# Adding the experts' rows into three rows per token in memory, in place of storing six

**Profiler page.** The page is one execution under the profiler, slowest core; times in us unless marked ns, Lnnn a source line. Parts: engine busy times, 40 slices in busy tenths (PEclk is TensorE's granted clock), DMA queues, the critical chain, the costliest instruction groups (busy, mean ns, idle before and its releaser), DMA issues.

```text
span 1094.8 us, 17860 instructions
## 1 busy us (share of the span) xinstructions
PE 907.2 (83%) x7242; PEld 489.3 (45%) x7242; DVE 361.8 (33%) x899; ACT 219.2 (20%) x457; POOL 141.3 (13%) x144
## 2 busy tenths in 40 slices
PE   4799999889998999989998869695959778685755
PEld 1464454558886864554543424242424233231222
DVE  1105486866554653533221202021111121100117
ACT  2212544323240412301111101011111010100102
POOL 0001005412160200010011101010111110100000
PEclk8898999998999999989999989898989898887978
DMA  9982550000414035423989999999999999999946
GB/s 371 392 313 77 192 196 3 0 2 3 123 30 139 4 122 245 186 106 122 410 346 423 424 417 418 399 421 386 405 402 403 376 421 381 417 380 382 361 177 263
DMA packets 47924, 291.24 MB, mean 266 GB/s; under 512 B 11456, under 2 KB 13632, under 8 KB 27216
## 3 DMA queue, kind: packets, MB, share of 16 engines
q1 hardware_dynamic: 38048, 270.75, 61.5%
q0 software_dynamic: 9792, 19.32, 4.7%
HBM read 284.89 MB, written 21.27 MB: 280 GB/s over the span
## 4 chain that ended last, share of the span: by engine, by line
PE 58%; DMA 31%; DVE 8%; issue 1%; ACT 1%; SPq 1%; DVEq 0%; POOLq 0%; ACTq 0%
PE ps L1744 53%; DMA arena<-in_w 26%; PE ps L1747 5%; DMA arena<-expert_rows 2%; DMA arena<-in_w_in 2%; DMA arena<-in_w_ada 1%; DVE arena L1193 1%; DVE arena L1422 1%; DVE arena L447 1%; DVE arena L1459 0%; DVE arena L1283 0%; DVE early L1266 0%; DMA expert_rows<-arena 0%; DVE arena L1725 0%; DVE arena L1282 0%
## 5 line engine op out<-in xcount | busy, mean ns | idle before, releaser
L1744 PE MATMUL ps<-arena 64*64 64x32 f32 (+9 forms) x5906 | 709.7, 390 | 134.1 <-DMA arena<-in_w 107.6
L1744 PEld LDWEIGHTS ps<-arena 64*64 64x64 f32 (+4 forms) x5906 | 345.1, 151 | 438.4 <-issue 372.9
L1525 DVE TENSOR_TENSOR arena<-arena,ps 128x256 f32<-128x256 f32 x36 | 15.2, 421 | 345.4 <-ACT arena L1047 345.4
L1047 ACT ACTIVATE arena<-ps 128x256 f32<-128x256 f32 x36 | 13.8, 383 | 358.9 <-PE ps L1744 358.9
L1747 PEld LDWEIGHTS ps<-const,arena 128*128 128x128 f32 x486 | 60.6, 169 | 46.1 <-issue 39.5
L1747 PE MATMUL ps<-const,arena 128*128 128x128 f32 x486 | 77.4, 289 | 2.4 <-DVE arena L1166 0.9
L710 POOL DMA_INDIRECT expert_rows<-modrow,arena x16 | 16.6, 1035 | 254.4 <-DVE arena L1665 191.3
L710 POOL DMA_INDIRECT expert_rows<-arena x17 | 17.6, 1034 | 237.3 <-DVE arena L1665 196.8
L1193 DVE SCALAR_TENSOR_TENSOR arena<-ps,col,arena 128x127 f32<-128x127 f32 (+1 forms) x60 | 24.9, 414 | 64.3 <-ACT arena L816 62.4
L1744 PE MATMUL ps<-arena,const 128*128 128x384 f32 (+4 forms) x144 | 32.6, 362 | 15.1 <-DMA arena<-expert_rows 14.3
L1744 PE MATMUL ps<-arena,small 128*32 128x512 f32 x192 | 27.1, 654 | 16.5 <-DMA arena<-in_w_ada 16.5
(11 more groups left out here) (232 smaller groups left out, 632.7 us busy)
## 6 DMA issues: line engine op xcount, KB each, us to landing
arena<-in_w SPq DMA_DIRECT2D x64, 2048.0 KB, 22.0
arena<-in_wd SPq DMA_DIRECT2D x64, 1024.0 KB, 21.8
arena<-in_w_ada SPq DMA_DIRECT2D x24, 1024.0 KB, 7.6
arena<-expert_rows SPq DMA_DIRECT2D x6, 1536.0 KB, 15.0
arena<-in_w_in SPq DMA_DIRECT2D x3, 2048.0 KB, 20.6
arena<-in_w_out SPq DMA_DIRECT2D x8, 512.0 KB, 6.2
arena<-mod_scratch SPq DMA_DIRECT2D x8, 512.0 KB, 8.8
arena<-in_w_in SPq DMA_DIRECT2D x1, 3072.0 KB, 23.2
```

What stands on the lines that cost most here:

```text
L1047: act.activation(sgl[n % 2], ps[:, 2 + n % 2, 0:FF], ACT.Silu).then_inc(sem("sg"), 1)
L1525: dve.tensor_tensor(hid[n % 2], sgl[n % 2], ps[:, 2 + n % 2, FF:2 * FF], ALU.mult).then_inc(sem("hid"), 1)
L1744: return pe.matmul(out, lhsT, rhs, start=start, stop=stop, skip_group_check=True)
```

**Starting point.**

- median of 3: 1099.2 us (1097.52 to 1099.36)
- profiled execution, its own time: 1096.64 us
- its span in the trace: 1094.8 us
- TensorE / VectorE / ScalarE / GpSimd busy: 83% / 33% / 20% / 13% of the span
- mean granted TensorE clock: 0.918
- moved by DMA: 291.24 MB, mean 266 GB/s
- queue of the plain loads (q1): 270.75 MB, 61.5% of 16 engines' span
- queue of GpSimd's gathers and scatters (q0): 19.32 MB, 4.7%

**Reference program.**

```python
def moe(h, p):
    x2 = h.reshape(-1, h.shape[-1])
    n = x2.shape[0]
    scores = jax.nn.sigmoid((x2 @ p['router_w']).astype(f32))
    ...
    _, eidx = lax.top_k(jnp.where(emask > 0, biased, -jnp.inf), TOP_K)
    wsel = jnp.take_along_axis(scores, eidx, axis=-1)
    wsel = wsel / jnp.sum(wsel, axis=-1, keepdims=True) * ROUTED_SCALE
    gates = jnp.sum(jax.nn.one_hot(eidx, N_EXPERTS, dtype=f32) * wsel[..., None], axis=-2).astype(h.dtype)

    def expert(acc, e):
        wg, wu, wd, ge = e
        y = (jax.nn.silu(x2 @ wg) * (x2 @ wu)) @ wd
        return acc + ge[:, None] * y, None

    routed, _ = lax.scan(expert, jnp.zeros_like(x2), (p['expert_wg'], p['expert_wu'], p['expert_wd'], gates.T))
    shared = (jax.nn.silu(x2 @ p['shared_wg']) * (x2 @ p['shared_wu'])) @ p['shared_wd']
    return (routed + shared).reshape(h.shape)

# in trunk_layer:
    x = x + gt_f * rmsnorm(moe(h, p), p['g_post_ffn'])
```

**Modification.**

`expert_rows` with six rows a token becomes `token_rows` with three: row `i*384 + token`, where `i` is the expert's place in its unit. The scatter adds to what stands there, and each scatter waits until the one before has landed. The tensor is set to zero once by a transfer that GpSimd issues in the mixer, beside that of the overflow lists. At the end nine reads of 512 KB replace six of 1.5 MB, and three additions a token tile replace six.

```diff
--- before.py
+++ after.py
@@ -39,6 +39,7 @@
 N_PAIR = (N_MID - N_TRIPLE) // 2
 N_UNIT = N_SINGLE + N_TRIPLE + N_PAIR
 N_LIST = T * E_N
+PART = 3
 NONE, MADE = 4096.0, 448
 NSLOT = 5
 
@@ -426,7 +427,7 @@
         expert_at = rk(454, E_N, 1).bitcast(I32)
         pdif = rk(518, 192).rearrange("p (t e) -> p t e", t=TT)
         vals = rk(840, 48).rearrange("p (t s w) -> p t s w", t=TT, s=N_STATIC)
-        yk_d = nc.dram_tensor("expert_rows", [T * TOP_K, D], F32).ap()
+        yk_d = nc.dram_tensor("token_rows", [PART * T, D], F32).ap()
         list_d = nc.dram_tensor("slot_lists", [N_LIST, 4], I32).ap()
 
         def cc(at, n=1):
@@ -599,10 +600,9 @@
             sp.wait_ge(sem("dn_ps"), N_STEP)
             sp.wait_ge(sem("scat"), 1)
             for t in range(TT):
-                src = yk_d[t * P * TOP_K:(t + 1) * P * TOP_K, :].rearrange("(p k) n -> p (k n)", k=TOP_K)
-                for hf in range(2):
-                    n = slice(hf * TOP_K * D // 2, (hf + 1) * TOP_K * D // 2)
-                    sp.dma_start(yk[t][:, n], src[:, n]).then_inc(sem(f"d_big{2 * t + hf}"), 16)
+                for r in range(PART):
+                    sp.dma_start(yk[t][:, r * D:(r + 1) * D], yk_d[r * T + t * P:r * T + (t + 1) * P, :]
+                                 ).then_inc(sem(f"d_big{2 * t + r // 2}"), 16)
             for t in range(TT):
                 for i, n in enumerate(PARTS):
                     sp.wait_ge(sem("fin"), 2 * t + i + 1)
@@ -670,6 +670,8 @@
             pool.wait_ge(sem("mod_st"), 128)
 
             pool.dma_start(list_d, A["c_list"]).then_inc(sem("d_list"), 16)
+            pool.dma_start(yk_d.rearrange("(p r) n -> p (r n)", p=P), A["c_zero"].partition_broadcast(P)
+                           ).then_inc(sem("d_list"), 16)
 
             def then(ins, n):
                 ins.then_inc(sem("gpre"), 1)
@@ -693,7 +695,7 @@
             pool.wait_ge(sem("zero"), 6)
             pool.wait_ge(sem("d_h2"), 48)
             pool.wait_ge(sem("slist"), 2)
-            last_token, last_row = T - 1, T * TOP_K - 1
+            last_token, last_row = T - 1, PART * T - 1
 
             def gather(n):
                 if n >= 4:
@@ -707,10 +709,12 @@
             def scatter(n):
                 pool.wait_ge(sem("yv"), STEP_OF[n] + 1)
                 pool.wait_ge(sem("ya"), STEP_OF[n] + 1)
+                if n:
+                    pool.wait_ge(sem(f"d_sc{(n - 1) % 2}"), 16 * ((n + 1) // 2))
                 pool.indirect_dma_start(out=yk_d,
                                         out_offset=bass.IndirectOffsetOnAxis(ap=unit_list(n)[:, 0:1], axis=0),
                                         in_=yb[n % 2], in_offset=None, bounds_check=last_row,
-                                        oob_is_err=False).then_inc(sem(f"d_sc{n % 2}"), 16)
+                                        oob_is_err=False, compute_op=ALU.add).then_inc(sem(f"d_sc{n % 2}"), 16)
 
             gather(0)
             gather(1)
@@ -720,6 +724,7 @@
             pool.memset(xg[3], 0.0).then_inc(sem("zero"), 1)
             pool.wait_ge(sem("zero"), 7)
             gather(3)
+            pool.wait_ge(sem("d_list"), 32)
             scatter(0)
             for n in range(1, N_UNIT):
                 if n + 3 < N_UNIT:
@@ -730,17 +735,17 @@
             for i in range(2):
                 pool.wait_ge(sem(f"d_sc{i}"), 16 * ((N_UNIT + 1 - i) // 2))
             with pool.If(flag > 0):
-                pool.wait_ge(sem("d_list"), 16)
+                pool.wait_ge(sem("d_list"), 32)
                 pool.wait_ge(sem("dve_over"), 4 + 5 * TT + 1)
                 for k in range(TT * TOP_K):
                     pool.indirect_dma_start(out=list_d,
                                             out_offset=bass.IndirectOffsetOnAxis(ap=desti[:, k:k + 1], axis=0),
                                             in_=rec[:, k, :], in_offset=None, bounds_check=N_LIST - 1,
                                             oob_is_err=False).then_inc(sem("d_list"), 16)
-                pool.wait_ge(sem("d_list"), 16 * (TT * TOP_K + 1))
+                pool.wait_ge(sem("d_list"), 16 * (TT * TOP_K + 2))
                 pool.dma_start(olist, list_d.rearrange("(b p e) w -> p b e w", b=3, p=P)
                                ).then_inc(sem("d_list"), 16)
-                pool.wait_ge(sem("d_list"), 16 * (TT * TOP_K + 2))
+                pool.wait_ge(sem("d_list"), 16 * (TT * TOP_K + 3))
                 for b in range(3):
                     with pool.Fori(0, E_N) as e:
                         n = e + b * E_N
@@ -752,12 +757,12 @@
                         pool.indirect_dma_start(out=xg[0], out_offset=None, in_=h2_d,
                                                 in_offset=bass.IndirectOffsetOnAxis(ap=ix[:, 1:2], axis=0),
                                                 bounds_check=last_token, oob_is_err=False).then_inc(sem("d_ovx"), 16)
-                        pool.wait_ge(sem("d_list"), 16 * (TT * TOP_K + 2))
+                        pool.wait_ge(sem("d_list"), 16 * (TT * TOP_K + 3))
                         pool.wait_ge(sem("over"), n * 11 + 10)
                         pool.sem_inc(sem("go"), 1)
                         pool.indirect_dma_start(out=yk_d, out_offset=bass.IndirectOffsetOnAxis(ap=ix[:, 0:1], axis=0),
                                                 in_=yb[0], in_offset=None, bounds_check=last_row,
-                                                oob_is_err=False).then_inc(sem("d_ovx"), 16)
+                                                oob_is_err=False, compute_op=ALU.add).then_inc(sem("d_ovx"), 16)
                         pool.wait_ge(sem("d_ovx"), (n + 1) * 32)
                         pool.sem_inc(sem("over"), 1)
             pool.sem_inc(sem("scat"), 1)
@@ -1602,7 +1607,7 @@
             dve.wait_ge(sem("slist"), 1)
             made = ps[:, 1, 0:4 * N_STATIC].rearrange("p (s w) -> p s w", w=4)
             own(dve.tensor_scalar(tcnt, made[:, :, 3], -float(BIG), float(BIG), ALU.mult, ALU.add))
-            dve.tensor_tensor(slist[:, :, 0:2], made[:, :, 0:2], wide(tcnt, 2), ALU.add)
+            dve.tensor_tensor(slist[:, :, 0:2], wide(made[:, :, 1], 2), wide(tcnt, 2), ALU.add)
             dve.tensor_copy(slist[:, :, 2].bitcast(F32), made[:, :, 2]).then_inc(sem("slist"), 1)
 
             dve.wait_ge(sem("rank"), 1)
@@ -1661,7 +1666,8 @@
                 at = UNITS[m][1]
                 for i, (o, w) in enumerate(slots(at)):
                     c = MADE + 12 * (m % 4) + 3 * i
-                    dve.tensor_scalar(lists[o:o + w, m, 0:2], ps[o:o + w, 7, c:c + 2], NONE, None, ALU.add)
+                    dve.tensor_scalar(lists[o:o + w, m, 0:1], ps[o:o + w, 7, c + 1:c + 2], NONE + T * i, None, ALU.add)
+                    dve.tensor_scalar(lists[o:o + w, m, 1:2], ps[o:o + w, 7, c + 1:c + 2], NONE, None, ALU.add)
                     ins = dve.tensor_copy(lists[o:o + w, m, 2:3].bitcast(F32), ps[o:o + w, 7, c + 2:c + 3])
                 ins.then_inc(sem("slist"), 1)
 
@@ -1713,9 +1719,9 @@
 
             def total(t, ks):
                 for k in ks:
-                    dve.wait_ge(sem(f"d_big{2 * t + 2 * k // TOP_K}"), 16 * (3 * KC // NRING + 1))
+                    dve.wait_ge(sem(f"d_big{2 * t + k // 2}"), 16 * (3 * KC // NRING + 2 - k // 2))
                     ins = dve.tensor_tensor(ysh[:, t, DV], ysh[:, t, DV], yk[t][:, k * D:k * D + 640], ALU.add)
-                    own(ins) if k < TOP_K - 1 else tell(ins, "moe")
+                    own(ins) if k < PART - 1 else tell(ins, "moe")
 
             def final(t):
                 s = min(t, 1)
@@ -1726,12 +1732,11 @@
                                                  in1=Gf[:, s, n], op0=ALU.mult, op1=ALU.mult))
                     tell(dve.tensor_tensor(res[:, t, n], res[:, t, n], ysh[:, t, n], ALU.add), "fin")
 
-            total(0, range(TOP_K))
-            total(1, range(3))
+            total(0, range(PART))
+            total(1, range(PART))
             dve.wait_ge(sem("d_mb"), 144 + 32)
             final(0)
-            total(1, range(3, TOP_K))
-            total(2, range(TOP_K))
+            total(2, range(PART))
             final(1)
             final(2)
 
@@ -2479,9 +2484,9 @@
             pe.wait_ge(sem("ya"), N_STEP)
             for t in range(TT):
                 mm(ps[:, t, 0:D - 640], ident, ysh[:, t, PV], True, False)
-                for k in range(TOP_K):
-                    pe.wait_ge(sem(f"d_big{2 * t + 2 * k // TOP_K}"), 16 * (3 * KC // NRING + 1))
-                    ins = mm(ps[:, t, 0:D - 640], ident, yk[t][:, k * D + 640:(k + 1) * D], False, k == TOP_K - 1)
+                for k in range(PART):
+                    pe.wait_ge(sem(f"d_big{2 * t + k // 2}"), 16 * (3 * KC // NRING + 2 - k // 2))
+                    ins = mm(ps[:, t, 0:D - 640], ident, yk[t][:, k * D + 640:(k + 1) * D], False, k == PART - 1)
                 ins.then_inc(sem("rows_ps"), 1)
 
 
@@ -2536,7 +2541,7 @@
     a["shared_wd"] = f["shared_wd"][0].reshape(P, 2 * D)
```

(3 more changed lines are left out.)

**Outcome.** Slower: a run takes 2.9% more time than it did.

The kernel after takes 1130.66 us (median of 4, 1127.37 to 1131.8) and the kernel before 1099.28 us beside it: a ratio of 1.0288, with a 95% interval of 1.0265 to 1.0311. It is 31 us slower. The profiled span is 1128.4 us, where it was 1094.8.

The account below looks back on a forecast made before the run. The prediction took the DMA engines as the bound from about 550 to 1045 us, then the read-back of the experts' rows. Its terms, -9.5 + 19 + 1, about +10 us, gave 1109; it predicted 1108 us, between 1087 and 1128.

Parts of the forecast that it names:

- The read-back at the end: After the last scatter: reads fall from 9.4 to 4.7 MB and additions from three to one, gaining about 9.5 us net.
- cost for the last scatter: At the end: waiting for the scatter before and reading as well as writing adds about 3 us to its 3.1.
- The engine time of the adding: In the DMA-bound experts' stretch: adding must also read 9.4 MB of destination rows, about 24 us of all engines.
- the rival that the reads would overlap with the writes: Adding scatters take hardly more engine time than plain ones: about 1089 us; faster by over 0.2% was given 0.33.
- How much of it lengthens the weight stream: In the experts' stretch: 19 of 24 us count, since some falls in small gaps and last scatters stand behind the loads.
- The waits in series: Between scatters: landing takes perhaps 15 us against 16 a unit, so only runs of single experts stall, 1 us.
- Setting the rows to zero: In the mixer, where DMA engines have room: setting 4.7 MB to zero costs nothing.

Follow-up runs that it names:

- run 8: Not a run's label: "run" is a verb here, of the last scatter's rows moving 8 at a time in the order even for gathers alone, 1101.19 us.

**Why the prediction was wrong.**

The forecast was 1108 us, in a range of 1087 to 1128 (its sum, 9.5 us less at the end and 19 and 1 more in the experts' part, gives 1109); measured were 1130.7. The direction was right. The main cause of the slower time is the adding: with plain scatters in place of adding ones, and all else of the change left in (the sum over a token's experts is then missing), the kernel took 1091.4 us, 39.3 less.

- **The read-back at the end: right.** The forecast had about 9.5 us less from the last scatter on, with 3 us of cost for the last scatter in it. Measured: 41.8 us became 33.3, so 8.5 less. Without the adding the end took 30.6 us. The last scatter itself went from 3.14 to 5.96 us, 2.8 more where 3 were forecast.
- **The engine time of the adding: right in kind and size.** About 24 us of all 16 engines were forecast for reading the destination rows. The gathers' and scatters' share between the first and the last scatter went from 8.7% of 536.1 us to 12.5% of 572.1: 46.6 to 71.5 us, +25. An added 4 KB row takes an engine 327 ns and a plain one 159, in the packet records. The kernel before with its plain scatters sent twice took 1137.3 us, 38 more than before, close to what the adding costs. So the rival that the reads would overlap with the writes and cost hardly anything (1089 us) is out.
- **How much of it lengthens the weight stream: the step that failed.** The forecast counted 19 of the 24 us, since some would fall in gaps. The stretch from the first to the last scatter grew by 36 us: the 25 in full, and 11 us more of idle time of the engines. The gaps were no room: in the main they were the idle time of the emptier engines while the fullest ones finished. The 95% share of the stretch is a mean over 16 engines, and the step read it as 5% of slack. When the tokens' order in their slots was changed so that gathers and scatters should both lie evenly, the kernel before the change took 1077.1 us (22 less), the changed kernel 1096.6 (34 less), and the adding cost 27.0 us in place of 39.3. The mean share rose to 0.98 in both, and the idle time in the stretch fell from 27 us to 11 and from 38 to 10. With that order the change makes the stretch about 24 us longer, which is the engine time and nothing more. In an order that should be even for gathers and uneven for scatters, nothing was gained (1101.2 and 1131.0 us), and exactly 8 packets were under way at once for 25 and 40 us of the stretch, where it was 2 and 4.
- **The waits in series: right, as far as can be told.** 1 us was forecast. In the kernel before, the waits alone gave 1098.9 us, no difference. With adding scatters, the stretch is 572.1 us in series and 569.5 with two in flight into six rows, one execution each, so not more than some 3 us, which can be noise.
- **Setting the rows to zero: wrong.** It was forecast as free, because the DMA engines have room in the mixer. With this transfer alone the kernel before took 1102.8 us, 1.4 to 4.8 more. While it runs, small loads of the state land in 18.6 us in place of 3.4, but no engine is seen to wait for one, and issued later in the mixer the transfer left them at 3.5 us and the changed kernel at 1129.5, no gain that could be told. In both places TensorE pauses while the 4.7 MB move, waiting for nothing that the trace names, and its granted clock falls behind the pause (0.83 and 0.55 in place of 1.00 over 10 us). What makes it pause stays open.

By the runs the sum is: all of the change but the adding -7.4 us (1091.4 - 1098.8, the zero transfer in it), the adding +39.3, together about +32; measured +31.4.

What stays open is the exact rule by which rows are dealt to engines. The rule used here, gathers by eight neighbouring partitions and scatters by the partition modulo 16, was inferred, and no record names an engine. For scatters it has the 8 packets at once behind it, for gathers only that the order made with it gains. A count by it (434 rows on the fullest engine before, 326 with the even order, at 0.16 us each) gives 17 us for the kernel before; 22 were measured, some 5 of them shorter packets of the weights. For the kernel after it gives 19 us, and 34 were measured. It also has the changed kernel 15 us slower in the order that is even for gathers alone (the fullest engine's rows would take 113 us in place of 98), and that run took 1131.0 us, 0.3 more. So it is shown that the order of the slots sets the idle time, and that the even order takes most of it away; the rule's sizes are not shown.

The fastest kernel that computes the reference is the kernel before the change with the even order: 1077.1 us, 0.9805 of before (0.9783 to 0.9826). Three rows a token do not pay there either: with the change on top it takes 1096.6 us.

**What to carry to other kernels.**

Where DMA engines are the bound, price an adding scatter as two plain ones, and at full, in the stretch where it is issued, and set the reads that it saves elsewhere against that. Don't read the last few per cent of a mean DMA share as slack before asking whether the engines are evenly loaded; for gathers and scatters with skipped rows, which partitions hold the valid rows is a free choice, and here it was worth 22 us. Don't price a bulk transfer at nothing because the DMA engines are idle on average where it runs: 4.7 MB cost some 3 us here, and moving them to another place gained nothing.

**What the runs showed that was not expected.**

- The order of the valid rows among the partitions of gathers and scatters moves a kernel by 2%: 1099.4 to 1077.1 us, with the same packets. For the kernel with adding scatters it is 3%, 1130.7 to 1096.6.
- An order that let the last scatter run 8 rows at a time in place of 16 left the time within 0.4%. The idle time of the engines was hardly changed, perhaps because the same order spread the gathers.
- The engine time of the weights, for the same bytes, fell from 461 to 456 us with the even order of the rows, and from 462 to 458 with adding scatters.
- Behind TensorE's pauses beside the 4.7 MB transfer its granted clock was 0.83 over 10 us, and 0.55 with the transfer in the later place, where it was 1.00 without the transfer.
- Adding on the way costs the queue's time but does not show in the page's megabytes: 18.04 MB before and 18.05 MB after, at 46.6 and 71.5 us of engine time.
- GpSimd's own instruction for an adding scatter takes 1.59 us in place of 1.01, which nothing waited for in the bound stretch.
